# First loads of a hybrid attention layer issued in turn, eleven more dummy matmuls, and three low parts moved from VectorE to GpSimd

**Profile.** How to read it: one execution, slowest core, us unless ns; L and a number is a source line. 1 busy time by engine, 2 the same in 40 slices (tenths; PEclk the granted TensorE clock), 3 DMA queues, 4 the chain that set the end, 5 groups by cost and what they waited for, 6 DMA issues and landing times.

```text
span 317.5 us, 4861 instructions; the slowest of 8 cores (314.6 to 317.5 us)
## 1 busy us (share of the span) xinstructions
PE 304.0 (96%) x1823; PEld 267.6 (84%) x1823; DVE 222.5 (70%) x408; ACT 204.5 (64%) x342; POOL 42.9 (14%) x40
## 2 busy tenths in 40 slices
PE   8689999999999999999999999999999999998992
PEld 6589988889988888887899999889999888786771
DVE  2769971648978877988688837656813556887994
ACT  3669865645554554947683674888644377897752
POOL 2020510000000001000000063330033100446400
PEclk9899999999999999999999999999999999999997
DMA  7838684200212240412413251522306306999901
GB/s 177 286 91 312 219 233 166 66 3 0 86 49 68 66 159 22 132 68 79 148 51 123 73 194 67 200 67 68 117 17 199 132 2 180 279 291 310 309 23 68
DMA packets 16361, 41.26 MB, mean 130 GB/s; under 512 B 1665, under 2 KB 7969, under 8 KB 16210
## 3 DMA queue, kind: packets, MB, share of 16 engines
q1 hardware_dynamic: 14832, 37.03, 36.9%
q0 software_dynamic: 1008, 2.83, 2.9%
q10 hardware_dynamic: 498, 1.09, 1.1%
HBM read 40.42 MB, written 0.52 MB: 129 GB/s over the span
## 4 chain that ended last, share of the span: by engine, by line
PE 82%; DVE 7%; ACT 5%; DMA 2%; issue 2%; SPq 0%; ACTq 0%; DVEq 0%
PE ps L574 20%; PE ps L576 20%; PE ps L575 20%; PE ps L783 6%; PE ps L752 6%; PE ps L740 3%; PE ps L739 3%; DMA raw<-in_w_chunks 2%; PE ps L594 2%; DVE wl L1036 1%; ACT ka L879 1%; DVE kb L1056 1%; PE ps L697 1%; DVE pt L1249 1%; ACT prob L994 0%
## 5 line engine op out<-in xcount | busy, mean ns | idle before, releaser
L574 PE MATMUL ps<-wh,xh 128*128 128x256 f32 (+1 forms) x224 | 71.1, 317 | 3.0 <-DVE xl L1189 2.1
L575 PE MATMUL ps<-wl,xh 128*128 128x256 f32 (+1 forms) x224 | 69.5, 310 | 0.0
L576 PE MATMUL ps<-wh,xl 128*128 128x256 f32 (+1 forms) x224 | 69.5, 310 | 0.0
L848 ACT ACTIVATE wh<-raw 128x1024 fp32r<-128x1024 f32 x48 | 49.8, 1055 | 17.2 <-PE ps L576 13.0
L574 PE MATMUL ps<-xh,wh 128*128 128x512 f32 (+2 forms) x136 | 52.5, 386 | 0.1
L576 PE MATMUL ps<-xh,wl 128*128 128x512 f32 (+2 forms) x136 | 51.4, 378 | 0.0
L575 PE MATMUL ps<-xl,wh 128*128 128x512 f32 (+2 forms) x136 | 51.3, 377 | 0.0
L1036 DVE TENSOR_TENSOR wl<-raw,wh 128x1024 fp32r<-128x1024 f32 x39 | 48.5, 1249 | 3.2 <-ACT wh L848 3.1
L574 PEld LDWEIGHTS ps<-wh,xh 128*128 128x128 f32 x224 | 42.8, 191 | 5.9 <-DVE xl L1189 2.3
L576 PEld LDWEIGHTS ps<-wh,xl 128*128 128x128 f32 x224 | 42.7, 191 | 2.3
L575 PEld LDWEIGHTS ps<-wl,xh 128*128 128x128 f32 x224 | 42.8, 191 | 1.8
(11 more groups left out here) (214 smaller groups left out, 481.4 us busy)
## 6 DMA issues: line engine op xcount, KB each, us to landing
raw<-in_w_chunks SPq DMA_DIRECT2D x50, 512.0 KB, 4.1
xt<-in_x SPq DMA_DIRECT2D x8, 512.0 KB, 6.2
over_h<-in_w_chunks SPq DMA_DIRECT2D x6, 512.0 KB, 6.7
over_l<-in_w_chunks SPq DMA_DIRECT2D x6, 512.0 KB, 7.3
w<-in_w POOLq DMA_DIRECT2D x1, 1024.0 KB, 10.5
table<-in_tab_slc POOLq DMA_DIRECT2D x1, 512.0 KB, 3.8
table<-in_tab_dil ACTq DMA_DIRECT2D x1, 512.0 KB, 4.0
x_own<-in_x POOLq DMA_DIRECT2D x1, 512.0 KB, 4.2
```

The costliest lines, as they stand in the source:

```text
L574: nc.tensor.matmul(dst, lh, rh, start=first, stop=False, skip_group_check=True)
L575: nc.tensor.matmul(dst, lh, rl, start=False, stop=False, skip_group_check=True)
L576: return nc.tensor.matmul(dst, ll, rh, start=False, stop=last, skip_group_check=True)
L848: nc.scalar.activation(high, given, ACT.Copy).then_inc(s_wh, 1)
```

**Timings so far.**

| what | value |
|---|---|
| median of 3 runs | 318.77 us (318.17 to 318.99) |
| the profiled execution | 319.22 us |
| span of its slowest core (core 1) | 317.5 us |
| spans of the 8 cores | 315.8, 317.5, 315.3, 314.8, 315.4, 315.4, 315.3, 314.6 us |
| granted TensorE clock of the 8 cores | 0.997, 0.989, 0.999, 0.997, 0.994, 0.997, 0.998, 0.998 |
| busy in the slowest core: TensorE, VectorE, ScalarE, GpSimd | 304.0, 222.5, 204.5, 42.9 us |

**Computes.**

```python
def rmsnorm(x, g):
    xf = x.astype(jnp.float32)
    y = xf * lax.rsqrt(jnp.mean(xf * xf, axis=-1, keepdims=True) + RMS_EPS)
    return (y * g.astype(jnp.float32)).astype(x.dtype)

def hybrid_layer(xn, w_in, ..., w_br_nsa, w_br_dil, w_out):
    proj = jnp.einsum('bsd,dc->bsc', xn, w_in)
    q_n, kv_n, g_n, z_n, qkv_d, z_d, mg = jnp.split(proj, offs, axis=-1)
...
    o_nsa = nsa_attention(q_n, kv_n, jax.nn.sigmoid(g_n), ...) * jax.nn.silu(z_n)
    o_dil = dilated_attention(qkv_d[:, :, 0] * scale, qkv_d[:, :, 1], qkv_d[:, :, 2], slopes_dil) * jax.nn.silu(z_d)
    mg = jax.nn.sigmoid(mg.reshape(B, S, 2, D_MODEL))
    merged = (mg[:, :, 0] * jnp.einsum('bsc,cd->bsd', o_nsa, w_br_nsa)
              + mg[:, :, 1] * jnp.einsum('bsc,cd->bsd', o_dil, w_br_dil))
    return jnp.einsum('bsd,de->bse', merged, w_out)

def reference(x, norm_g, ..., final_g):
    h = x
    xn = rmsnorm(h, norm_g[0])
    h = h + hybrid_layer(xn, ...)
    return rmsnorm(h, final_g)
```

**Modification.** In `ORDER`, eight dummy matmuls stand in a row ahead of `VN7:0` where one stood, five behind it where one stood, and three `Wl` words near the end are `Wp`. The SyncE queue issues the second load once GpSimd has written a small tile (`s_pad`), and each of the next five once the load two places before it has landed; the loads behind them are issued as before.

```diff
 ORDER = """
-F F F NM0 F F F F GB Wl SQ0 F Wh F GC XT0 F F NM1 SQ1 F Wl F VN7:0 F Wh XT1 VN7:1 SQ2 NM2 NM3 SQ3 E VN3:0 XT2 E VN3:1 SQ4 NM4
...
+F F F NM0 F F F F GB Wl SQ0 F Wh F GC XT0 F F NM1 SQ1 F Wl F F F F F F F F VN7:0 F F F F F Wh XT1 VN7:1 SQ2 NM2 NM3 SQ3
...
-S22 Wh T21 Wl PV20 X22 Wh BRnsa.0:0 L21 N22 Wl E O21 BRnsa.0:1 Wp Wh PV21 Wh T22 X23
-S23 Wl Wh Wp MG2:0 N23 Wh MG3:0 PV22 Wh Wh L22 Wh T23 MG2:1 MG3:1 Wl Wl PV23 Wl Wh Wh Wl E L23 E Wp BRdil.0:0 Wl Wp BRdil.1:0
-    O23 BRdil.0:1 Wh BRdil.1:1 G3 BRnsa.1:0 Wl Wh TB Wl Wh E Wh Wl E MT0 MT1 ME0 E BRnsa.1:1 Wp WO.1:0 Wh MT2 Wh ME1 Wl WO.0:0
-    MT3 Wl WO.1:1 ME2 Wh WO.0:1 Wl WO.0:2 ME3 WO.0:3 Wh Wl WO.1:2 Wh Wl WO.1:3 Wh Wl E E
+S22 Wh T21 Wl PV20 X22 Wh BRnsa.0:0 L21 N22 Wp E O21 BRnsa.0:1 Wp Wh PV21 Wh T22 X23
+S23 Wl Wh Wp MG2:0 N23 Wh MG3:0 PV22 Wh Wh L22 Wh T23 MG2:1 MG3:1 Wl Wl PV23 Wl Wh Wh Wp E L23 E Wp BRdil.0:0 Wl Wp
+    BRdil.1:0 O23 BRdil.0:1 Wh BRdil.1:1 G3 BRnsa.1:0 Wl Wh TB Wl Wh E Wh Wl E MT0 MT1 ME0 E BRnsa.1:1 Wp WO.1:0 Wh MT2 Wh
+    ME1 Wp WO.0:0 MT3 Wl WO.1:1 ME2 Wh WO.0:1 Wl WO.0:2 ME3 WO.0:3 Wh Wl WO.1:2 Wh Wl WO.1:3 Wh Wl E E
 """
 LOADS = "x0 w0 x1 w1 x2 x3 w2 x4 x5 w3 x6 x7 w4".split()
+PACED = 6
...
-                for word in LOADS:
+                def landed(word):
                     n = int(word[1:])
+                    if word[0] == "w":
+                        return s_raw[RAW[n]], 16 * RAW[:n + 1].count(RAW[n])
+                    return s_x[n % 3], 16 * (n // 3 + 1)
+
+                for j, word in enumerate(LOADS):
+                    n = int(word[1:])
+                    if j == 1:
+                        sp.wait_ge(s_pad, 1)
+                    if 2 <= j <= PACED:
+                        sp.wait_ge(*landed(LOADS[j - 2]))
                     if word[0] == "w":
                         load_chunk(n)
                         continue
```

More of the change, by code:

```diff
@@ L125 @@
 ORDER = """
-F F F NM0 F F F F GB Wl SQ0 F Wh F GC XT0 F F NM1 SQ1 F Wl F VN7:0 F Wh XT1 VN7:1 SQ2 NM2 NM3 SQ3 E VN3:0 XT2 E VN3:1 SQ4 NM4
-    XT3 Wh E Wl VN4:0 NM5 SQ5 Wl Wh GW VN4:1 XT4 SQ6 E VN5:0 VN5:1 SQ7 NM6 NM7 XT5 Wl Wh Q0:0 Wl Wh VN6:0 E VN6:1 XT6 XT7 Wl Wh
-    Wl Wh Q0:1 E Kslc.0:0 E Kslc.0:1 QE0 Kslc.1:0 E Wh QT0 Kslc.1:1 Wl VT:0 VT:1
+F F F NM0 F F F F GB Wl SQ0 F Wh F GC XT0 F F NM1 SQ1 F Wl F F F F F F F F VN7:0 F F F F F Wh XT1 VN7:1 SQ2 NM2 NM3 SQ3
+    E VN3:0 XT2 E VN3:1 SQ4 NM4 XT3 Wh E Wl VN4:0 NM5 SQ5 Wl Wh GW VN4:1 XT4 SQ6 E VN5:0 VN5:1 SQ7 NM6 NM7 XT5 Wl Wh Q0:0 Wl
+    Wh VN6:0 E VN6:1 XT6 XT7 Wl Wh Wl Wh Q0:1 E Kslc.0:0 E Kslc.0:1 QE0 Kslc.1:0 E Wh QT0 Kslc.1:1 Wl VT:0 VT:1
 S0 E VTT N0 Ck.0:0 X0 Ck.1:0 VTE
```

**Outcome.** The edit cost 1.2% of the run time.

The changed kernel is slower: 1.0118 times the time before, 95% interval 1.0069 to 1.0167. Its two undisturbed executions took 321.91 and 322.90 us; in four others two or four cores of one die ran at a lower clock (340 to 342 us), and the comparison leaves those out. In the profiled execution (322.90 us) the eight cores had spans of 321.1, 320.8, 320.1, 317.5, 321.0, 319.8, 319.4 and 318.1 us.

The account below looks back on a forecast made before the run. Arrivals bound the start, then TensorE runs almost without a gap. Slowest core near 315.7 us, plus 1.7 us between span and time, with 0 to 0.5 us lost at the end: 317.3 us, range 316.3 to 318.5.

Parts of the forecast that it names:

- the step on the end: Near the end, moving three low parts off VectorE gains nothing; the third is tight on GpSimd, 0 to 0.5 us lost.
- The step on the start: At the start, chunk 0 leaves the path and dummies hold XT1 until 14.1 us; VN3 at 17.6 us, 1.6 us less.
- The rival of the prediction: Two loads in flight use the DMA less well, chunk 1 or x1 late, plus late low part: 319.8 us; slower 0.07.

**Why the prediction was wrong.**

**What was expected.** 317.3 us, 0.5% faster than before: 1.6 us won at the start, 0 to 0.5 us lost at the end. Its own terms give slightly more, 315.7 and 1.7 us, or 317.4 us, before anything is lost at the end. The kernel became 1.18% slower (interval 0.7% to 1.7%), about 322.4 us.

**The main cause: the step on the end.** The prediction held that moving three low parts from VectorE to GpSimd gains nothing and loses 0 to 0.5 us, since it only asked when each low part would be ready for its own matmul. With the three moves alone, without the change at the start, the kernel took 1.0114 times the time before (1.0089 to 1.014), which is nearly the whole loss in time, and TensorE waited for none of these low parts. What was lost was VectorE's time: a VectorE operation with both inputs in SBUF stands still until the GpSimd subtraction at work has ended. In the changed kernel a cut of 1.22 us took 3.32 us and ended 1.13 us behind GpSimd's instruction; a sum of 0.43 us took 2.02 us. The Trainium skill, in "SBUF — State Buffer", section "Who interferes with whom", says that a VectorE instruction with two SBUF inputs contends with a GpSimd instruction that reads SBUF, and that the one issued second blocks fully. By that rule the held-up cut takes the rest of GpSimd's instruction and its own time, and the trace agrees (GpSimd until 289.05 us, the cut until 290.18 us). When each of GpSimd's instructions was split into halves, the held-up cuts fell to 2.1 and 2.2 us and the kernel took 1.0043 times the time before (1.0004 to 1.0083, on another chip).

In the first two of the three collisions the subtraction that blocked VectorE was not a moved one, but one that GpSimd had before. Moving a low part shifts what follows on both engines: the first move turned an order round (the cut had begun 0.24 us ahead of GpSimd's subtraction, now it came 0.24 us behind it), and the second pushed a subtraction back, so that it ran when the cut came. Only the third moved low part blocked VectorE itself.

**Which move costs what.** The held-up operations stand in VectorE's queue ahead of what TensorE needs next. The second move (ahead of `L23` in `ORDER`) alone took 1.0071 times the time before (1.0046 to 1.0095): it delays the fold of the last head, and TensorE's wait for `og_dil_l`, the low part of the dilated branch's output, ahead of that branch's products grew from 1.1 to 2.3 us. The third (ahead of `WO.0:0`) alone brought a wait of 0.7 us for the merged rows in its trace, and 0.6 us of mean span; the time itself, 1.0007 (0.9981 to 1.0033), shows no difference. The first (ahead of `E O21`) wasn't run alone; its sign, a cut of 3.25 us near 275 us and a TensorE wait of 0.4 us behind it, is in the run of all three, not in that of the second. On cores that kept their clock the three add up: from the product near 266 us that waits for the values (`v`) to the first matmul behind the wait for `og_dil_l` TensorE took 25.2 us before, 26.4 us with the second move and 26.8 us with all three, and from there to the last matmul 17.97 us before and 18.5 us with the third move or all three. That is 0.4, 1.2 and 0.6 us, 2.2 us in all.

**The clock.** The prediction put no price on what an idle TensorE at the end does to its clock; this is the other term that it left at nothing. Behind the wait of 2.0 us the granted clock fell to 0.50 on four cores of the changed kernel's profiled execution and stayed at 1.00 on two; from there to the last matmul one of the first took 20.24 us and one of the second 18.54 us. So 1.7 us are the clock's on a core that is hit. The slowest core of eight had a granted clock under 0.9935 over its span in all four executions with the three moves alone and in all nine with the second alone. The other two cores of that profiled execution, 321.1 and 320.8 us, the slowest and the third slowest, had a granted clock of 0.90 from 266 to 290 us already, ahead of the wait, and of 0.81 from 294 us on, and waited 0.4 us only; no run here shows why. With the three moves alone 5 of 8 cores on average were under that clock, in the kernel before 0.7. Why one core is hit and the next isn't stays open; both had waited equally long.

**The step on the start.** Here the prediction said that with two loads in flight chunk 0 and the first tile come earlier, that sixteen dummies then hold the turning of the second tile until 14.1 us on every core, and that from VN3:0, the first product of token tile 3, on every core needs the same 298.1 us. The numbers came out on core 0, 14.15 and 17.61 us against 14.1 and 17.6, but by luck: the turning of the second tile (XT1) was not held by the dummies there. It started 5.89 us behind ScalarE's high cut of weight chunk 0, as before the change (5.88 us), and TensorE still waited 0.28 us for a low part of the first tile ahead of its first product; the dummies alone would have let it start near 13.6 us (an estimate from the 6.05 to 6.07 us between the two turnings with the dummies alone). Only on two of the eight cores did the dummies set it. The arrival of chunk 0, which the change was to take off the path, stayed on it on the other six. What held is that the second tile is turned at the full clock, in 1.04 to 1.09 us on every core, where it had taken 1.98 us on the late core before.

The core that was late before, and with which the prediction reckoned its 1.6 us, was a matter of that execution: in three other profiled executions with the old start the latest core began VN3:0 at 18.0, 18.3 and 18.6 us instead of 19.25 us, and in 23 executions of the kernel before each of six cores was the slowest at least once. Other cores are late now: with the start alone XT1 began at 15.5 us on core 4, VN3:0 at 19.0 us. And the same 298.1 us did not hold: the loads behind the first came late, TensorE waited 1.4 us for a normed tile at 27 us on core 6, and five cores took 0.7 to 2.0 us longer up to 266 us. In the changed kernel's profiled execution one core did (core 4, 1.9 us longer). The start alone measured 1.001 (0.9989 to 1.003) times the time before, with a mean span that grew by 1.0 us. The dummies alone changed the mean span by 0.1 us (on another chip), so by difference the paced loads cost that 1 us; they weren't run alone. Nor did they bring chunk 0 early: its high cut began at 7.85 us on the mean core before, at 7.89 us in the changed kernel and at 8.47 us with the start alone, since it was issued at 2.36 us instead of 1.26 us, which took back what the emptier queue gave (5.88 instead of 7.15 us to land on core 0).

**The sum.** In mean spans: the start 1.0 us, the end 3.1 us, together 4.1 us; the changed kernel had 319.6 us against 315.7 us, 3.9 us more. The parts add up.

**The rival of the prediction.** Its way to the slower side (late chunks at the start, a late low part, 319.8 us) named the start's loss rightly in kind, though the waits were mostly for later token tiles, and the end's wrongly; the two parts of it were priced at 1 us and together missed 2.6 us.

**What to carry to other kernels.**

Before work goes from VectorE to GpSimd, look in both timelines for the VectorE operations with two SBUF inputs that will run beside it: each may take as long as GpSimd's instruction on top of its own time, and only where none of them stands ahead of TensorE's next operand is the move free. Look too at what GpSimd does next: its later instructions shift too, and may then meet a VectorE operation that they had missed. If the move must be made, GpSimd's instruction can be split: in halves it held VectorE up for less here, at the price of waits of 0.5 and 0.6 us for the low parts themselves. When TensorE is busy nearly all the time and a move takes load from an engine that it hardly waits for, there is little to win and a wait of 2 us to lose, with the clock behind it. A late core in one profile is no bound to count a gain from: take the spread over executions first.

**What the runs showed of the hardware.**

- A held-up VectorE operation is booked as busy time: 3.32 us for a subtraction of 1.22 us with both inputs in SBUF, with no wait in the profile. VectorE's longest durations of a line show it, not its waits.
- It works in the other direction too: GpSimd's subtraction, 2.38 us when it came first, took 3.26 us when a VectorE cut had begun 0.21 us ahead of it (298.10 and 298.31 us on core 4 of the changed kernel).
- Operations of VectorE that read PSUM and one SBUF tile ran at their usual 0.37 us each within GpSimd's instruction.
- The clock after the same TensorE wait of 2.0 us was 0.50 on one core and 1.00 on another of the same execution. A wait of 2.1 us that came from a late chunk was followed by 0.50 too.
